# Loads asked for when needed, norm1's gain spread on the chip, later groups' h1 turned by DMA, the first convolution by blocks

## The edit

- GpSimd issues the first three blocks of w_in before any other work, the fourth and fifth after the third and fourth normed row; before, it issued one, then the second after two row powers.
- SyncE asks at first only for x's tiles 0 and 1, the identity, one row of g1 (4 KB in place of 512 KB) and the first cosines. The rest follows behind normed rows: x's tiles two or one at a time, the constants once the Q block is there, tiles 5 and 6 once the V block is there, xr and g2b later.
- The row of g1 is spread over the 128 partitions by two matmuls with a row of ones, and two copies by ScalarE.
- For groups 1 to 3 step P is empty. SyncE turns hb0 to h1T by DMA, SBUF to SBUF, and the next normed row waits until that has landed (h1_in).
- Group 0's convolution goes block by block (four C, four X, four B), not channel group by channel group behind the first four; group 4's three convolution steps move from group 0 into group 1.
- VectorE has some added waits on matmuls that read what it writes over.

```diff
-FIRST = ("K0 X0*2 Y0 K0 X0 P0 Y0 X0 K0 P0 Y0 X4 P0 Y0 K0*6 P0 Y4 Q0*3 P4 Q0 Q4 Q0*4 Q4 R0.00 Q0 X1 Q0 R0.01 Q0 Y1 Q0 R0.02 Q4 P1 "
-         "G0 R0.10 G0 Z4 G0 X1 R0.03 G0 Y1 R0.11 G4 R0.04 P1 C0 R0.12 C0*2 X1 C0 R0.20 C4 Y1 R0.13 "
-         "R0.21 C0*2 R0.22 P1 C0 R0.14 C0 R0.30 X1 C0*2 R0.31 R0.23 C0 Y1 C0 R0.32 C4 R0.24 C4 P1 R0.33 ")
-MIDDLE = ("Qn Xm {0} Qn {1} Ym Qn {0} Gn Pm Gn Rn.00 Gn*2 Rn.01 J4 Qn Xm Qn Rn.02 Ym Qn S4 Bo Bo Pm J4 Rn.03 Bo No Rn.10 Bo "
+FIRST = ("K0*3 X0*2 Y0 P0 X0 Y0 P0 Y0 K0 Q0 P0 X0 Y0 K0 Q0 P0 X4 Y4 Q0 P4 K0*2 Q0 Q4 K0*2 Q0*4 Q4 R0.00 Q0*2 R0.01 Q0*2 "
+         "R0.02 Q4 G0 X1 R0.10 G0 Z4 G0 Y1 P1 R0.03 G0 R0.11 G4 R0.04 C0 X1 R0.12 C0*2 Y1 P1 C0 R0.20 R0.13 "
+         "C0 R0.21 C0 R0.22 X1 C0 R0.14 R0.30 C0 Y1 P1 R0.31 C0 R0.23 C0 R0.32 X1 C0 R0.24 C0 Y1 P1 R0.33 ")
+MIDDLE = ("Qn Xm {0} Qn {1} Ym Qn {0} Gn {2} Pm Gn Rn.00 Gn*2 {2} Rn.01 J4 Qn Xm Qn Rn.02 Ym Qn S4 Bo {2} Bo Pm J4 Rn.03 Bo No Rn.10 Bo "
...
-                 .format("S4" if g == 1 else "", "R0.34" if g == 1 else ""))
+                 .format("S4" if g == 1 else "", "R0.34" if g == 1 else "", "C4" if g == 1 else ""))
...
-        return (k, 0) if k < 4 else ((k - 4) // 2, 1 + k % 2)
+        return k % 4, k // 4
...
+        def h1_in_place(e, t):
+
+            if ("x", t) in TP:
+                turned_out(e, ("x", t))
+            else:
+                e.wait_ge(h1_in, 16 * (XO[t] - 4))
...
+            for half, bk in enumerate((pS, pO)):
+                pe.matmul(bk[:, :, :], lhsT=qf[0:1, 0, :], rhs=g1b[0:1, half * 512:(half + 1) * 512],
+                          start=True, stop=True).then_inc(g1_full, 1)
...
-                if stage == "P":
+                if stage == "P" and g in (0, 4):
...
-                    turned_out(pe, ("x", t))
+                    h1_in_place(pe, t)
...
+                    if i == 0:
+                        for half, bk in enumerate((pS, pO)):
+                            act.wait_ge(g1_full, half + 1)
+                            act.activation(out=g1b[:, half * 512:(half + 1) * 512], in_=bk[:, :, :], func=AF.Copy).then_inc(g1_done, 1)
...
-                    if i:
+                    if 0 < i < 6:
                         turned(dve, ("x", BY_X[i - 1]))
+                    elif i:
+                        h1_in_place(dve, BY_X[i - 1])
...
+                        if g:
+                            filled(dve, ("o", MIX[g - 1][-1], 1))
...
                 if stage == "Y":
                     i = XO[T[k]]
+                    if 2 <= g < 4:
+                        filled(sp, last_conv(g - 2))
                     sp.wait_ge(hb0_done, i + 1)
-                    if i < 2 or 5 <= i < NT - 2:
-                        load_x(i + 5 if i < 2 else i + 2)
-                    elif i < 4:
-                        load_xr(i - 2)
+                    if 0 < g < 4:
+                        sp.dma_start_transpose(out=h1(g)[:, :, cols(T[k])], in_=hb0[:, :]).then_inc(h1_in, 16)
+                    if i == 0:
+                        load_x(2)
+                        load_x(3)
+                    elif i == 1:
+                        load_x(4)
+                        load_cs(2)
+                        sp.wait_ge(w_in_in[BQ], 16)
...
                     elif i == 4:
+                        sp.wait_ge(w_in_in[BV], 16)
+                        load_x(5)
+                        load_x(6)
+                    if 5 <= i < NT - 2:
+                        load_x(i + 2)
...
             load_x(0)
             sp.dma_start(out=identf[:, :], in_=ident_d).then_inc(id_in, 16)
-            sp.dma_start(out=g1b[:, :], in_=g1b_d).then_inc(g1_in, 16)
+            sp.dma_start(out=g1b[0:1, :], in_=g1_d).then_inc(g1_in, 16)
             load_cs(0)
-            for dst, src in ((sig[:, :, :], sig_d), (geps[:, :, :], geps_d)):
-                sp.dma_start(out=dst, in_=src).then_inc(decay_in, 16)
-            for i in range(1, 5):
-                load_x(i)
-            load_cs(1)
...
+            load_x(1)
```

More of the change, by code:

```diff
@@ L130, in _count @@
             xo[T[k]] = len(xo)
-        elif st == "P":
+        elif st == "P" and g in (0, 4):
             tp["x", T[k]] = len(tp)
@@ L244, in build_program @@
     w_down_d = din("w_down", [DFF, D])
-    g1b_d = din("g1b", [128, D])
+    g1_d = din("g1", [1, D])
     g2b_d = din("g2b", [128, D])
@@ L365, in build_program @@
         xb_in = [sem("xb_in%d" % i) for i in range(4)]
-        cs_in = [sem("cs_in%d" % i) for i in range(2)]
+        cs_in = [sem("cs_in%d" % i) for i in range(3)]
         decay_in = sem("decay_in")
@@ L369, in build_program @@
         h2T_in = [sem("h2T_in%d" % i) for i in range(5)]
-        sc_in = sem("sc_in")
+        sc_in, h1_in = sem("sc_in"), sem("h1_in")
+        g1_full, g1_done = sem("g1_full"), sem("g1_done")
         x2_out = [sem("x2_out%d" % i) for i in range(2)]
@@ L476, in turn @@
                 ins.then_inc(pt_full, 1)
+            pe.wait_ge(pool_own, 2)
+            pe.wait_ge(g1_in, 16)
+            for half, bk in enumerate((pS, pO)):
+                pe.matmul(bk[:, :, :], lhsT=qf[0:1, 0, :], rhs=g1b[0:1, half * 512:(half + 1) * 512],
+                          start=True, stop=True).then_inc(g1_full, 1)
             pe.wait_ge(identb_done, 1)
@@ L499, in tensor_program @@
                     pe.wait_ge(w_in_in[BG], 16)
-                    turned_out(pe, ("x", T[-1]))
+                    h1_in_place(pe, T[-1])
                     if g == 4:
@@ L655, in scalar_program @@
                     square(0, i, T[k], src)
-                elif stage == "P":
+                    if i == 0:
+                        for half, bk in enumerate((pS, pO)):
+                            act.wait_ge(g1_full, half + 1)
+                            act.activation(out=g1b[:, half * 512:(half + 1) * 512], in_=bk[:, :, :], func=AF.Copy).then_inc(g1_done, 1)
+                elif stage == "P" and g in (0, 4):
                     t = T[k]
@@ L779, in gated @@
                 turned(dve, ("on", t))
+                if 4 <= t < SMP:
+                    filled(dve, ("o", t - 4, 1))
                 for h in range(4):
@@ L794, in vector_program @@
             dve.tensor_copy(out=identb[:, :], in_=identf[:, :]).then_inc(identb_done, 1)
-            dve.wait_ge(g1_in, 16)
+            dve.wait_ge(g1_done, 2)
             for stage, g, k in WORK:
@@ L818, in vector_program @@
                         bk = filled(dve, ("q", t, blk))
-                        dve.wait_ge(cs_in[int(t >= 4)], 16)
+                        dve.wait_ge(cs_in[0 if t < 4 else 2 if t == SMP else 1], 16)
                         if i >= 2:
@@ L1013, in gpsimd_program @@
             mark(pool.memset(mhalf[:, :], -0.5))
+            mark(pool.memset(qf[0:1, 0, :], 1.0))
             settle()
@@ L1101, in load_cs @@
             def load_cs(i):
-                part = slice(0, 4) if i == 0 else slice(4, NT)
+                part = (slice(0, 4), slice(4, SMP), slice(SMP, NT))[i]
                 sp.dma_start(out=cs[:, part, :, :], in_=cs_d[:, part, :, :]).then_inc(cs_in[i], 16)
@@ L1114, in at_once @@
                     i = XO[T[k]]
+                    if 2 <= g < 4:
+                        filled(sp, last_conv(g - 2))
                     sp.wait_ge(hb0_done, i + 1)
-                    if i < 2 or 5 <= i < NT - 2:
-                        load_x(i + 5 if i < 2 else i + 2)
-                    elif i < 4:
-                        load_xr(i - 2)
-                    elif i == 4:
+                    if 0 < g < 4:
[7 more added lines that the diff above has]
+                        sp.wait_ge(w_in_in[BQ], 16)
+                        for dst, src in ((sig[:, :, :], sig_d), (geps[:, :, :], geps_d)):
+                            sp.dma_start(out=dst, in_=src).then_inc(decay_in, 16)
+                        sp.dma_start(out=sc_tok[0:32, :, :], in_=sc_d.rearrange("b (c n) -> b c n", c=4)).then_inc(sc_in, 16)
+                        for dst, src in ((maskp[:, :], maskp_d), (masks[:, :], masks_d), (gngT[:, :], gngT_d),
+                                         (cwT[:, :, :], cwT_d), (m1c[:, :], m1_d)):
+                            sp.dma_start(out=dst, in_=src).then_inc(const_in, 16)
+                    elif i == 4:
+                        sp.wait_ge(w_in_in[BV], 16)
[3 more added lines that the diff above has]
+                        load_x(i + 2)
+                    if i == 5:
+                        load_cs(1)
+                    elif i == 6:
+                        load_xr(0)
+                        load_xr(1)
+                    elif i == 7:
                         sp.dma_start(out=g2b[:, :], in_=g2b_d).then_inc(g2_in, 16)
@@ L1128, in at_once @@
                     elif g == 2:
-                        turned_out(sp, ("x", BY_X[-1]))
+                        h1_in_place(sp, BY_X[-1])
                     elif g == 3:
@@ L1248 @@
         "w_down": f(w_down)[0],
-        "g1b": np.ascontiguousarray(np.broadcast_to(f(norm1_g)[0][None, :], (128, D))),
```

(1 more changed line is left out.)

## The computation

```python
# D_MODEL 1024, 4 retention heads of 128, 512 convolution channels, D_FF 2816; float32 in and out
h = rmsnorm(x, norm1_g)
q, k, v, g, bg, cg, xt = split(h @ w_in)             # seven column blocks of 512
o, R_new = retention_chunkwise(rotary(q), rotary(k) * HD**-0.5, v, ret_state)
o_ret = silu(g) * (groupnorm(o) * ret_gn_g)
u = cg * xt
o_conv = bg * sum(conv_w[j] * ext(conv_state, u)[:, j:j + L] for j in range(3))
x = x + concat([o_ret, o_conv]) @ w_out
h2 = rmsnorm(x, norm2_g)
x = x + (silu(h2 @ w_gate) * (h2 @ w_up)) @ w_down
y = rmsnorm(x, norm_f_g)                             # outputs: y, new conv states, new retention states
```

## Baseline

| what | before |
|---|---|
| median of 3 runs (lowest, highest) | 884.48 us (884.28, 885.79) |
| the profiled execution: its own time, span of its slowest core | 886.44 us, 884.6 us |
| spans of the 8 cores | 873.4 to 884.6 us |
| TensorE busy (share of the span) | 817.2 us (92%) |
| VectorE, ScalarE, GpSimd busy | 372.4, 224.3, 179.4 us |
| mean granted TensorE clock, core 0 | 0.985 |
| TensorE busy in 0:15, 15:30, 30:45, 45:60 us | 1.01, 4.30, 10.64, 14.89 us |
| DMA share in the same stretches | 0.87, 1.02, 1.09, 1.13 |
| TensorE busy in 90:110, 110:130 us | 16.43, 12.29 us |

### Profiler output for the unedited kernel

How to read it: one execution, slowest core, us unless ns; L and a number is a source line. 1 busy time by engine, 2 the same in 40 slices (tenths; PEclk the granted TensorE clock), 3 DMA queues, 4 the chain that set the end, 5 groups by cost and what they waited for, 6 DMA issues and landing times.

```text
span 884.6 us, 13865 instructions; the slowest of 8 cores (873.4 to 884.6 us)
## 1 busy us (share of the span) xinstructions
PE 817.2 (92%) x4546; PEld 425.0 (48%) x4604; DVE 372.4 (42%) x700; ACT 224.3 (25%) x448; POOL 179.4 (20%) x287
## 2 busy tenths in 40 slices
PE   0698869999999999997999999999999999999996
PEld 0345445554555554443445555444444455465552
DVE  1442675796588477733232232231331242322323
ACT  2235324533443333312101101101121121111211
POOL 1741115443354155400002010000100000100001
PEclk9989989999999999999999999999999999999999
DMA  9999302562363666996789998564140040130401
GB/s 215 243 174 182 63 24 73 182 200 64 115 203 98 119 110 204 167 198 183 156 162 179 230 145 177 156 118 144 47 143 1 24 143 1 52 92 1 143 1 72
DMA packets 94824, 110.70 MB, mean 125 GB/s; under 512 B 21858, under 2 KB 76514, under 8 KB 94756
## 3 DMA queue, kind: packets, MB, share of 16 engines
q1 hardware_dynamic: 51924, 69.70, 27.0%
q0 software_dynamic: 37936, 26.74, 23.4%
q10 hardware_dynamic: 4896, 13.37, 4.0%
HBM read 96.36 MB, written 35.72 MB: 149 GB/s over the span
## 4 chain that ended last, share of the span: by engine, by line
PE 81%; DVE 6%; DMA 6%; issue 4%; ACT 2%; POOL 1%; DVEq 0%; SPq 0%; ACTq 0%; POOLq 0%
PE pb L458 57%; PE pb L618 18%; DMA w_in<-w_in 3%; PE pT L475 2%; DMA xin<-x 2%; PE pb L572 2%; DVE oT L781 1%; DMA x_s<-xr 1%; DMA xr<-x 1%; DVE rm L827 1%; DVE ra L825 1%; DVE Ccp L790 1%; ACT on L644 1%; DVE u L863 0%; ACT junk L631 0%
## 5 line engine op out<-in xcount | busy, mean ns | idle before, releaser
L458 PE MATMUL pb<-h2T,gu 128*128 128x384 bf16 (+1 forms) x1760 | 325.8, 347 | 0.0
L458 PEld LDWEIGHTS pb<-h2T,gu 128*128 128x128 bf16 x1760 | 172.1, 98 | 152.1
L944 DVE TENSOR_TENSOR aT<-pb,sgg 128x384 bf16<-128x384 f32 (+1 forms) x110 | 67.2, 611 | 234.3 <-PE pb L458 234.3
L735 ACT ACTIVATE sgg<-pb 128x384 bf16<-128x384 f32 (+1 forms) x110 | 58.5, 532 | 321.9 <-PE pb L458 321.9
L458 PE MATMUL pb<-h1T,w_in 128*128 128x512 bf16 x496 | 118.5, 386 | 0.8
L618 PE MATMUL pb<-wdnB,aT 128*128 128x512 bf16 x464 | 102.1, 379 | 0.6
L458 PE MATMUL pb<-w_in,h1T 128*128 128x512 bf16 x371 | 92.1, 397 | 5.3 <-DMA w_in<-w_in 4.3
L951 DVE TENSOR_TENSOR xr<-pb,xr 128x512 f32<-128x512 f32 x68 | 47.0, 692 | 107.6 <-PE pb L618 107.6
L995 POOL TENSOR_SCALAR ms<-ss 128x1 f32<-128x1 f32 x50 | 13.6, 271 | 385.0 <-ACT junk L631 383.8
L458 PEld LDWEIGHTS pb<-h1T,w_in 128*128 128x128 bf16 x512 | 49.2, 99 | 53.7 <-issue 3.0
L618 PEld LDWEIGHTS pb<-wdnB,aT 128*128 128x128 bf16 x476 | 46.5, 98 | 55.9
(11 more groups left out here) (106 smaller groups left out, 646.5 us busy)
## 6 DMA issues: line engine op xcount, KB each, us to landing
xr<-x_s SPq DMA_DIRECT2D x34, 512.0 KB, 7.0
xr<-x SPq DMA_DIRECT2D x19, 512.0 KB, 5.5
x_s<-xr ACTq DMA_DIRECT2D x17, 512.0 KB, 5.6
x_s<-xr SPq DMA_DIRECT2D x17, 512.0 KB, 4.9
y<-xr SPq DMA_DIRECT2D x16, 512.0 KB, 2.7
xin<-x SPq DMA_DIRECT2D x14, 512.0 KB, 4.8
w_in<-w_in POOLq DMA_DIRECT2D x7, 1024.0 KB, 32.7
gu<-w_gate POOLq DMA_DIRECT2D x11, 512.0 KB, 9.9
```

The source lines that it names most:

```text
L458: ins = pe.matmul(bk[:, 0:N], lhsT=lhsT, rhs=rhs, start=(i == 0), stop=(i == len(chunks) - 1))
L735: act.activation(out=sgg[n % 2][:, 0:N], in_=bk[:, 0:N], func=AF.Silu).then_inc(free_sem(("f", g, fc, 0)), 1)
L944: dve.tensor_tensor(out=aT[:, a_slot(g, fc), 0:N], in0=bk[:, 0:N], in1=sgg[FO[g, fc] % 2][:, 0:N], op=ALU.mult).then_inc(free_sem(("f", g, ...
```

## Expected

The prediction took the kernel to wait for data at the start, then to be bound by TensorE back to back: 884.5 - 14 - 5.4 - 2 + 2, about 865 us, range 855 to 877 us.

## On the chip

New time over old: 0.9879, so faster.

The changed kernel takes 874.4 us (873.6 to 875.23, 4 runs) against 885.12 us before (884.28 to 885.79, 4 runs): ratio 0.9879, 95% interval 0.9862 to 0.9897, which is 10.7 us less. The forecast was 865 us, with a range of 855 to 877 us.

The account below looks back on a forecast made before the run.

Parts of the forecast that it names:

- The start, forecast at 14 us: Start of the kernel: K block lands near 28 to 30 us instead of 43.5; most of the 14 us gain stays.
- The turning, forecast at 5.4 us: Groups 1 to 3: twelve tiles leave TensorE's turning at 0.45 us each, 5.4 us of TensorE time on the path.
- The waits, forecast to shrink by 2 us: TensorE's waits for VectorE's gating (11.0 us) and the normed row (1.9 us) shrink by perhaps 2 us as group 4's convolution moves.
- the 2 us set against it for colliding transfers: A loss of 2 us set against the gains, for DMA transfers that collide.
- The new order, counted as nothing: First convolution by blocks: taps come close together, VectorE bounds it as before; nothing counted beyond the 2 us of shrinking waits.
- The rival, a slow landing that holds VectorE: Groups 1 to 3: hb's one buffer makes each group wait some 8 us, 24 in all, about 889 us; slower: chance 0.06.

## Review

### Why the prediction was right in direction and half in size

**The main cause.** The gain of 10.7 us comes mostly from turning the later groups' h1 by DMA. With the new loads and the old order of steps, all tiles turned on TensorE, the kernel took 882.81 us (the kernel before: 883.68 us in the same runs); with the turning by DMA added it took 875.51 us. The loads bring 1 to 3 us of it, and the new order of steps 2.4 us at most.

**The start, forecast at 14 us, brought about 3.** That is the step that failed. The forecast took the landing of the K weight block (43.5 us before, 28 to 30 us after) for the moment that starts TensorE's continuous run, and put nothing for the work that TensorE does ahead of K. The landing was forecast well: it came at 30.2 us. But ahead of K lie five q steps, the products of the four prompt tiles and the sample tile with the Q block. Before, on the slowest core, they ended at 39.5 us and TensorE waited only 4.31 us for K; over the eight cores its waits for weight blocks from 34 to 64 us came to 1.9 to 6.6 us, median 3.6. That waiting is what an earlier landing could remove, and it did: none is left, and the first state product starts 3.0 us earlier.

TensorE did not reach K any sooner: the eight cores began it at 39.9 us before and 40.8 us after (medians), 10.7 us behind its landing on the slowest core, though the Q block was begun 9 us earlier. On that core the third and fourth q step waited 2.52 and 2.11 us for the next normed row. The turns of the rows begin 6.0 us apart: the third row's power stands behind the rotary work of the q step before in GpSimd's queue, the fourth row is squared by ScalarE only when it has copied the third. On another core of the same execution the second and fourth step took only 1.89 us each, its rows came 5.6 us apart, and it reached K at 38.28 us instead of 40.87. With all normed rows ahead of the first q step, TensorE reached K at 37.8 us (median) and the kernel took 872.72 us. With x's tiles asked for earlier it took 876.31 us, but there the Q block landed later too. So the order of the steps holds 3 us at K; how the rest is shared by the chain of one row, the arrival of x and the clock isn't settled. The measured 874.4 us lies inside the stated range (855 to 877 us) though its largest term was off by 11 us: the range was wide, and the turning gave more than its forecast.

The fourth q step took 3.44 us at a mean granted clock of 0.53, so nearly all at the lower level of 1.2 GHz; from 40.87 us on, at 1.00, eight matmuls take 1.73 us, start to start. The first q step took 3.57 us, where the clock column has 1.00, so there only the matmuls' own times show the slow clock. Of it the Trainium skill (TensorE: Matmul & The Clock Gate, in the section Wait — 56ns, not 53.3ns?) says that matmuls of 512 columns start 426.7 ns apart cold and 215.7 ns warm. The trace agrees: eight of them in 3.57 us at the start, and in 1.89 us later, the last one's own duration included.

**The turning, forecast at 5.4 us, brought 7.3 in the old order.** The 12 turns at 0.45 us of TensorE were not all: with the rows turned on TensorE it also waits, from 130 to 400 us on one core, 2.3 us for normed rows and 1.4 us for ScalarE's copies. Both waits are gone with DMA, others have grown by 2.0 us, and 5.4 + 1.7 is 7.1 us. That sum is an estimate: from 60 to 130 us the waits grew by 0.5 us (median of the cores). The Trainium skill (VectorE: DVE Perf Modes, The three transpose paths) gives 390 ns for a 128x128 transpose on TensorE and 1309 ns by DMA. Here eight of them take 0.45 us on TensorE, as they follow each other closely, and 3.3 us or more by DMA, so by its own time the DMA is the slower path, and it wins since it is off TensorE.

**The waits, forecast to shrink by 2 us, moved.** The forecast said that TensorE's 11.0 us for VectorE's gating and 1.9 us for a normed row would shrink as the sample group's convolution leaves the crowded place. From 88 to 400 us the first fell to 6.0 us and the second is gone, but the wait for the masked scores grew from 5.8 to 11.0 us and new ones of 4.7 us (the residual rows) and 1.3 us (a turned tile) came. Over the eight cores all waits from 60 to 370 us come to about 24 us before and 23 us after. The granted clock moved as well, which the forecast had no term for: from 110 to 130 us 0.74 to 0.83 before, 1.00 after. What the 2 us set against it for colliding transfers were worth isn't shown.

**The new order, counted as nothing, ties the two engines together when TensorE turns the rows.** The forecast said that by blocks the taps would come close together and that VectorE would bound the convolution. It did not ask what a turn in TensorE's order of steps would meet there. With the new order and all tiles turned on TensorE the kernel took 892.95 us: VectorE waited 4.67 us for a product, did its taps and the normed row, and TensorE waited 4.70 us for that row, 8.3 us in four such waits. TensorE was busy 10.15 us of the 20 from 90 to 110 us, at a granted clock of 0.66; the changed kernel, 13.88 us at 0.83. With only group 1 turned on TensorE it took 885.27 us. In the new order as written the turning by DMA is thus worth about 19 us. By the start of the feed-forward it has brought 16.1 us there and 7.5 in the old order; behind tile 4 the two gain the same 5 us, and the excess lies in group 1, where the new list puts each turn directly behind the norm of its row and the old one three to five steps later. Which part of it the convolution by blocks has, and which the place of the turns, isn't shown.

**The rival, a slow landing that holds VectorE, was real and did not turn the outcome.** The first turned tile took 13.6 us to land and VectorE stood 6.3 us for it. The forecast had put 8 us for each of the three later groups if landings were as slow as a weight block's. Only the first was slow: from 200 to 300 us the transfers took 3.3 us, and TensorE waited for a turned tile but once, 1.3 us.

### What to carry to other kernels

When a late transfer is taken off the front of a kernel, read how long the engine really waits for it, on every core: the earlier landing gives back about that wait, here 3.6 us in the median and not the 14 us by which the transfer moved. Then list what the engine does between its start and that transfer, and what chain feeds that work. A step that turns another engine's result in TensorE's fixed order costs its own time and, where it stands close behind that result, the other engine's backlog; moved to a DMA with slack before its use it cost less here, even where the DMA took seven times as long. When two parts of a change touch the same steps, undo them in a square of four kernels and not one at a time, and see that each corner has its steps in places that suit it: here the turns on TensorE stood where they had been free to stand only because the DMA did them, and their own cost and that of their place can't be told apart.

### What the runs showed of the hardware that was not expected

A DMA that turns one 128x1024 tile, SBUF to SBUF, took 13.6 us to land when issued near 66 us (13.0 to 13.6 on the eight cores), with a DMA share of 1.14 from 60 to 75 us, and 3.3 us at 200 to 300 us. The loads that SyncE issued right behind it landed late as well: x's tile after 13.7 us and the 768 KB of cosines after 16.3 us. With group 1 turned on TensorE, so without that transfer ahead of them, the same two took 7.6 and 10.9 us:

```profile
cs_sb<-cs SPq DMA_DIRECT2D x1, 768.0 KB, 10.9
xin<-x SPq DMA_DIRECT2D x1, 512.0 KB, 7.6
```

Whether they wait in the queue behind the turning or share some path with it, these runs don't tell.
